# Key/value and query units with tokens on partitions, head norms and rotary inside the units

## The edit

The three units get the tokens as the stationary operand (`act_a`, `act_b` in blocks of 128) and 512 weight columns as the moving one, so that queries, keys and values come out with tokens on partitions and values need no turning. The sum of squares of a head is then an accumulation along the row on the scalar engine; the inverse root is a power on GpSimd; rotary acts along rows, with the gains multiplied into its tables. Keys are normalised before they are turned; the inverse root of a query goes into the scale of the softmax. Keys are worked on during the first query unit, the first four query heads during the second, the last four during attention. The 16 modulation tiles that lay in the key/value unit (8) and the first query unit (8) lie in the key/value unit; the 8 of the second query unit are spread over both query units. The second weight group of the convolution unit is split (`lo`) in attention step 10.

```diff
+            def gemm_tokens(u, tiles, ready=None, late_mid=None):
+                for kg in range(4):
+                    pe.wait_ge(hi_done, u * 4 + (kg + 1))
...
+                    for bank, src, t in tiles:
+                        for kc in range(4):
+                            k = 4 * kg + kc
+                            for a in (0, T):
+                                mm = pe.matmul(bank, src[:, k, a + t:a + t + P], w_hi[:, kg % 2, kc * 512:kc * 512 + 512],
+                                               start=(k == 0 and a == 0), stop=False)
+                    mm.then_inc(hi_used, 1)
+                    pe.wait_ge(lo_done, u * 4 + (kg + 1))
+                    for bank, src, t in tiles:
+                        for kc in range(4):
+                            k = 4 * kg + kc
+                            mm = pe.matmul(bank, src[:, k, t:t + P], w_lo[:, kg % 2, kc * 512:kc * 512 + 512],
+                                           start=False, stop=(k == 15))
...
+                    if kg == 2 and late_mid:
+                        late_mid()
...
-            gemm(U_KV, act_a, (normed, 0, 2), with_ctx=True, first=True)
-            with pe.Fori(0, 2) as m:
-                gemm(m + U_Q, act_a)
...
+            gemm_tokens(U_KV, [(acc[0], act_a, 0), (acc[1], act_a, P), (acc[2], act_b, 0), (acc[3], act_b, P)], (normed, 0, 2))
+            gemm_tokens(U_Q, [(aux[0], act_a, 0), (aux[1], act_a, P)], late_mid=turn_keys)
+            gemm_tokens(U_Q + 1, [(aux[2], act_a, 0), (aux[3], act_a, P)], late_mid=lambda: turn_queries(0, acc[2:4]))
...
             for i in range(2 * N_Q):
+                if i == 6:
+                    pe.wait_ge(qt_copied, 4)
                 if i + 2 < 2 * N_Q:
                     scores(i + 2)
+                if i == 4:
+                    turn_queries(1, aux[2:4])
                 turn(i)
```

On the vector engine:

```diff
+ATTN_TILES = (4, 5, 7, 8, 9, 11, 13, 15)
...
+            def rotated(val, tmp, cos, sin, heads, squared):
+                for half in range(2):
+                    o = tmp.rearrange("p (h a f j) -> p h a f j", h=heads, a=2, f=2)[:, :, :, half, :]
+                    i = val.rearrange("p (h a f j) -> p h a f j", h=heads, a=2, f=2)[:, :, :, 1 - half, :]
+                    t = sin.rearrange("p (a f j) -> p a f j", a=2, f=2)[:, :, half, :].unsqueeze(1)
+                    mark = own.done(TT(o, i, t.to_broadcast([P, heads, 2, 32]), ALU.mult))
+                dve.wait_ge(hsq_ready, squared)
+                own.wait(mark)
+                by_head = val.rearrange("p (h d) -> p h d", h=heads)
+                own.wait(own.done(TT(by_head, by_head, cos.unsqueeze(1).to_broadcast([P, heads, P]), ALU.mult)))
+                return TT(val, val, tmp, ALU.add)
...
+            body(U_KV, lambda: None, keys, mod=0, tiles=EIGHT + [(1, i) for i in range(8)], mid=head_tables, slots=EARLY)
+            body(U_Q, lambda: None, first_queries, mod=2, tiles=EIGHT[0:4], mid=keys_scaled, slots=EARLY)
+            body(U_Q + 1, lambda: None, None, mod=2, tiles=EIGHT[4:8], mid=lambda: query_scales(0), slots=EARLY, closing=True)
...
                 largest(i)
                 if i:
                     normalize(i - 1)
-                if i % 2:
-                    mod_tiles([(MU_ATTN, i // 2)], NARROW)
+                if i in (2, 3):
+                    queries(1, i - 2)
+                if i == 3:
+                    head_var(2)
+                if i == 6:
+                    query_scales(1)
+                if i == 10:
+                    lo(U_CONV, 1)
+                if i in ATTN_TILES:
+                    mod_tiles([(MU_ATTN, ATTN_TILES.index(i))], NARROW)
```

`queries(m, tt)` waits for the copy of 128 tokens by 4 heads and calls `rotated` on it; `keys` does so for the latent keys, `keys_scaled` multiplies keys with their inverse roots, `head_tables` forms four tables by four multiplications of 256 columns. On the scalar engine:

```diff
+            def query_squares(m, tt):
+                act.wait_ge(psum_full, 4 * (U_Q + m) + 2 * tt + 2)
+                if m:
+                    act.wait_ge(qt_full, 2)
+                f(q_tok[:, tt, :], aux[2 * m + tt][:, :], ACT.Copy).then_inc(psum_free, 2)
+                act.wait_ge(psum_free, 4 * (U_Q + m) + 2 * tt + 2)
+                for h in range(4):
+                    head_squares(m + 1, 4 * tt + h, q_tok[:, tt, h * P:h * P + P])
...
+            body(U_KV, key_squares)
+            body(U_Q, lambda: (query_squares(0, 0), query_squares(0, 1)), turned=keys_turned)
+            body(U_Q + 1, turned=lambda: queries_turned(0, acc[2:4]))
...
             for i in range(2 * N_Q):
                 exponent(i)
+                if i < 2:
+                    query_squares(1, i)
+                if i == 5:
+                    queries_turned(1, aux[2:4])
```

More of the change, by code:

```diff
@@ L87 @@
 for _name, _n in (("c", 16), ("c_ctx", 16), ("mod_b", 192), ("mix_g", 32), ("ffn_g", 32), ("final_g", 16),
-                  ("q_norm", 1), ("k_norm", 1), ("ev_conv", 24), ("od_conv", 144), ("od_conv_b", 48),
+                  ("ev_conv", 24), ("od_conv", 144), ("od_conv_b", 48),
                   ("skip", 16), ("f_b1", 1), ("f_freq", 1), ("f_b2", 1), ("minus_t", 4)):
@@ L105 @@
 NORM_STEPS = (17, 34, 51, 119, 136, 204)
-ROT_INDEX = {0: 0, 2: 1, 3: 2, 4: 3, 5: 4}
 TWO_PI_PARTS = (6.28125, 0.0019350051879882812, 3.0199159795074593e-07)
@@ L214, in bass_dit_kernel @@
         inv = late[:, :].rearrange("p (r t) -> p r t", r=4)
-        rope = late
         fh = late[0:FHID, 0:2 * T].rearrange("p (i t) -> p i t", i=2)
@@ L236, in bass_dit_kernel @@
         probT = scr[:, 5120:7168].rearrange("p (i k t) -> p i k t", i=2, k=4)
-        vT = scr[:, 5120:6144].rearrange("p (g s) -> p g s", g=N_KV)
-        hsq = scr[:, 4096:5120].rearrange("p (i s) -> p i s", i=2)
-        diag = scr[:, 6144:7168].rearrange("p (i s) -> p i s", i=2)
+        cos_q, sin_q, g_q, g_k = late[:, 0:2 * P], late[:, 2 * P:4 * P], late[:, 4 * P:6 * P], late[:, 6 * P:8 * P]
+        cos_k, sin_k = scr[:, 5120:5120 + 2 * P], scr[:, 5120 + 2 * P:5120 + 4 * P]
+        upper = early_b[:, 8:16, :].rearrange("p k t -> p (k t)")
+        k_tok = upper[:, 0:1024].rearrange("p (b n) -> p b n", b=4)
+        k_tmp = upper[:, 1024:1536].rearrange("p (b n) -> p b n", b=2)
+        sq_dump = upper[:, 1536:2560].rearrange("p (i d) -> p i d", i=8)
+        q_tok = upper[:, 2560:3584].rearrange("p (b n) -> p b n", b=2)
+        q_tmp = upper[:, 3584:4096]
         c_blk = scr[:, 4096:5120].rearrange("p (f t) -> p f t", f=4)
@@ L249, in bass_dit_kernel @@
         NARROW = [m_raw[:, i % 2, :] for i in range(4)]
-        def pair(n):
-            return kT[:, :, n * T:n * T + T] if n < 2 else qT[:, 2 * n - 4:2 * n - 2, :]
         u_blk = scr[:, 0:1024].rearrange("p (f t) -> p f t", f=4)
@@ L299, in bass_dit_kernel @@
         x_done = sem("x_done")
-        ctx_full = sem("ctx_full")
-        ctx_free = sem("ctx_free")
         dve_s = sem("dve_s")
@@ L340, in bass_dit_kernel @@
         hsq_ready = sem("hsq_ready")
-        hsum_full = sem("hsum_full")
         hvar_ready = sem("hvar_ready")
         hroot_ready = sem("hroot_ready")
[L344 to L350, removed]
+        k_raw = sem("k_raw")
+        k_ready = sem("k_ready")
+        kt_full = sem("kt_full")
+        kt_copied = sem("kt_copied")
+        q_ready = sem("q_ready")
+        qt_full = sem("qt_full")
+        qt_copied = sem("qt_copied")
         s_full = sem("s_full")
@@ L405, in mod_tiles, with unit @@
                         .then_inc(m_landed[i % 4], 16)
-            def unit(u, w, row, col, own=(), before=(), first=False, slots=WIDE, old=None):
+            def unit(u, w, row, col, own=(), before=(), first=False, slots=WIDE, old=None, rest=2):
                 for kg in range(4):
@@ L418, in unit @@
                     if kg < 2:
-                        mod_tiles(before[2 * kg + 4:2 * kg + 6], old or slots)
+                        mod_tiles(before[rest * kg + 4:rest * kg + rest + 4], old or slots)
                     else:
@@ L445, in _ @@
             unit(U_KV, ev_w_in, 0, ATTN_W, mods(0), first=True, slots=EARLY)
-            unit(U_Q, ev_w_in, 0, 0, mods(1), mods(0), slots=EARLY)
-            unit(U_Q + 1, ev_w_in, 0, 512, mods(2), mods(1), slots=EARLY)
+            unit(U_Q, ev_w_in, 0, 0, mods(2)[0:4], mods(0) + mods(1), slots=EARLY, rest=6)
+            unit(U_Q + 1, ev_w_in, 0, 512, mods(2)[4:8], slots=EARLY)
             def mix_mods(n):
@@ L456, in _ @@
                              .rearrange("(c p) n -> p c n", p=P)).then_inc(landed[kg], 16)
-                if kg < 2:
-                    mod_tiles(mods(2)[2 * kg + 4:2 * kg + 6], EARLY)
             mod_tiles(mods(MU_ATTN), NARROW)
@@ L510, in _, with gemm @@
         def _(pe):
-            def gemm(u, rhs, ready=None, with_ctx=False, mid=None, first=False, opening=False, closing=False, banks=acc):
+            def gemm(u, rhs, ready=None, mid=None, first=False, opening=False, closing=False, banks=acc):
                 def product(part, kg, ft, kc, a):
@@ L517, in product @@
                     start, stop = k == 0 and part == "hi" and a == 0, k == 15 and part == "lo"
[L518 to L521, removed]
```

(170 more changed lines are left out.)

## The program it belongs to

```python
pl = modulate(x, norm_mix_g[l], sh1, sc1) @ w_in
hc = modulate(xc, norm_mix_g[l], csh1, csc1)
pc = hc @ w_in[:, KV_LO:KV_HI]                         # context: keys and values alone
k_c, v_c = attn_kv(pc, ev_k_norm[e], None)             # context keys: no rotary
k_l, v_l = attn_kv(pl[..., KV_LO:KV_HI], ev_k_norm[e], rope)
q_l = attn_q(pl[..., :ATTN_W], ev_q_norm[e], rope)     # 8 heads of 128, 2 key/value heads
...
# attn_q, attn_kv: rms_norm over each head's 128 values times a gain, then the axial rotary
out = jnp.stack([x1 * cs - x2 * sn, x2 * cs + x1 * sn], axis=-2)
# latent_attention, per head
p = jax.nn.softmax(s * d ** -0.5, axis=-1)             # over 256 latent and 256 context keys
```

## The kernel as it stood

| | |
|---|---|
| median of three runs | 2461.99 us (2461.99 to 2464.33) |
| span of the profiled execution | 2461.7 us |
| PE busy over the span | 2365.8 us (96%) |
| DVE busy | 1827.1 us (74%) |
| ACT busy | 1020.7 us (41%) |
| key/value unit | 150.4 to 198.3 us |
| query units | 198.3 to 244.4 us |
| values turned, head norms, rotary | 244.4 to 279.3 us |
| attention | 279.3 to 324.3 us |
| load of one modulation tile (512 KB), issue to landing | 6.5 us (median of 180) |

### Profiler output for the unedited kernel

One profiled execution on the slowest core, in us unless ns is written; L12 is line 12 of the kernel. 1 busy time (PEld: TensorE's weight loads), 2 busy tenths in 40 slices (PEclk: granted clock), 3 DMA queues, 4 the chain that ended last, 5 costly groups with the idle time before them and its releaser, 6 DMA issues. The chain is left out here.

```text
span 2461.7 us, 37186 instructions
## 1 busy us (share of the span) xinstructions
PE 2365.8 (96%) x14336; PEld 2055.0 (83%) x14336; DVE 1827.1 (74%) x2432; ACT 1020.7 (41%) x968; POOL 0.2 (0%) x4
## 2 busy tenths in 40 slices
PE   5989799998999999999989999999899999999998
PEld 2369478887888888888889989999788888888887
DVE  3557769998888888888888777775878655665565
ACT  3532334444444444444443233234444444444444
POOL 0000000000000000000000000000000000000000
PEclk7799899999999999999999999999999999999999
DMA  9887178896888888888875566555677555555552
GB/s 345 303 320 280 48 277 325 334 341 252 307 290 312 314 305 306 298 313 316 300 256 189 206 222 216 201 190 203 231 282 268 185 189 204 187 174 194 199 187 104
DMA packets 266041, 613.80 MB, mean 249 GB/s; under 512 B 12208, under 2 KB 12336, under 8 KB 265456
## 3 DMA queue, kind: packets, MB, share of 16 engines
q1 hardware_dynamic: 260992, 602.08, 68.6%
q10 hardware_dynamic: 4912, 9.77, 1.1%
HBM read 605.51 MB, written 6.29 MB: 249 GB/s over the span
## 5 line engine op out<-in xcount | busy, mean ns | idle before, releaser
L891 DVE TENSOR_TENSOR w_lo<-w_raw,w_hi 128x2048 fp32r<-128x2048 f32 x372 | 849.1, 2289 | 252.7 <-ACT w_hi L1411 237.9
L1411 ACT ACTIVATE w_hi<-w_raw 128x2048 fp32r<-128x2048 f32 x372 | 709.7, 1912 | 572.2 <-PE acc L522 187.8
L579 PE MATMUL acc<-act_a,w_hi 128*128 128x512 f32 x1216 | 293.9, 394 | 8.1 <-issue 4.5
L579 PE MATMUL aux<-act_a,w_hi 128*128 128x512 f32 x1216 | 290.1, 391 | 0.0
L579 PE MATMUL acc<-act_b,w_hi 128*128 128x512 f32 x1216 | 290.1, 391 | 0.0
L579 PEld LDWEIGHTS acc<-act_a,w_hi 128*128 128x128 f32 x1216 | 225.8, 190 | 54.5 <-issue 5.8
L522 PE MATMUL acc<-act_a,w_hi 128*128 128x256 f32 x1920 | 262.6, 287 | 7.3 <-DVE summed L931 4.3
L579 PEld LDWEIGHTS acc<-act_b,w_hi 128*128 128x128 f32 x1216 | 223.5, 188 | 43.2
L579 PEld LDWEIGHTS aux<-act_a,w_hi 128*128 128x128 f32 x1216 | 223.4, 188 | 43.3
L522 PEld LDWEIGHTS acc<-act_a,w_hi 128*128 128x128 f32 x1920 | 248.4, 195 | 10.8 <-issue 4.5
L579 PE MATMUL aux<-act_b,w_hi 128*128 128x512 f32 x1024 | 244.3, 391 | 0.0
(11 more groups left out here) (163 smaller groups left out, 1986.1 us busy)
## 6 DMA issues: line engine op xcount, KB each, us to landing
w_raw<-ffn_w SPq DMA_DIRECT2D x256, 1024.0 KB, 7.2
m_raw<-mod_rest SPq DMA_DIRECT2D x180, 512.0 KB, 6.5
scr<-mod_rest SPq DMA_DIRECT2D x140, 512.0 KB, 7.0
w_raw<-od_w_in SPq DMA_DIRECT2D x48, 1024.0 KB, 8.1
w_raw<-ev_w_in SPq DMA_DIRECT2D x36, 1024.0 KB, 9.2
w_raw<-mod_first SPq DMA_DIRECT2D x32, 1024.0 KB, 8.8
w_raw<-ev_w_out SPq DMA_DIRECT2D x16, 1024.0 KB, 9.7
w_raw<-od_w_out SPq DMA_DIRECT2D x16, 1024.0 KB, 5.2
```

The source lines that it names most:

```text
L579: return pe.matmul(banks[:, ft, :], w_hi[:, kg % 2, kc * 512 + ft * P:kc * 512 + ft * P + P], rhs[:, k, :], start=(k == 0), stop=False)
L891: TT(w_lo[:, kg % 2, :], w_raw[:, kg, :], w_hi[:, kg % 2, :].bitcast(F32), ALU.subtract)\
L1411: return act.activation(out_, in_, func, **kw)
```

## Expected

The tensor engine fills the units, then waits 34.9 us on a chain paced mostly by the vector engine; attention is a chain with no engine full. 2462.0 - 33.4 - 4.3 + 9.5 = 2434 us, range 2427 to 2443.

## On the chip

Faster: a run takes 1.2% less time than it did.

| | before | after |
|---|---|---|
| median, us | 2462.8 | 2432.32 (2431.13 to 2434.37, four runs) |
| ratio of after to before | | 0.988, 95% interval 0.9868 to 0.9891 |
| span of the profiled execution, us | 2461.7 | 2432.6 |

What follows compares the result with a forecast made beforehand.

Steps and rivals of the forecast that it cites:

- The stage that vanishes: Between query units and attention: nearly all of the 34.9 us leaves the path, 1.5 us of wait stays; about -33.4 us.
- The units: Key/value and two query units: streaming 512 instead of 256 columns per matmul shortens 24 batches, 4.00 to 3.82 us; about -4.3.
- Attention: In attention: rotating the second four heads, the weight split and delayed first exponentials add +9.5 us.
- the three operations: In attention: two rotations of about 2.3 us each, one per token tile, and the weight split of 2.3 us.
- The other 2.6 us of its term: At attention's start: the scalar engine's eight squares and two copies delay the first exponentials; part of the +9.5 us.
- Room for sixteen tiles in the key/value unit: Key/value unit: 19.6 us of idle vector engine fits eight more modulation tiles (10.4 us) and the tables (2 us).
- The outcome that it named against itself: Key/value unit: sixteen tiles through four slots take 104 us against 46, total about 2490 us; chance of slower 0.04.

## Looking back

### Why the prediction was right

The forecast was 2434 us, in a range of 2427 to 2443; it came to 2432.32. Its three terms came to -33.1, -5.3 and +8.15 us, together 2 us more than foretold; untouched code, 1.1 us longer in the profiled execution, hides part of that in the total. The main cause is the one it named: the 34.9 us in which head norms and rotary stood alone between the query units and attention are gone from the path, and attention pays 8.15 us for the part of the work that moved into it.

**The stage that vanishes (-33.4 foretold).** The prediction took nearly all of it off, with 1.5 us of copies and turns left before the first scores. The stage fell from 34.92 us to nothing; the first scores start with the end of the last unit. The turns are paid inside the units instead: with keys and first queries handled behind the units, the two query units took 43.52 us instead of 45.34, so 1.8 us. Net -33.1, close to the term, in another place. What the prediction did not separate is why the stage could go. With the new operations for keys and the first four heads put back in a row behind the units, the stage took 15.55 us and the kernel 2447.83: 15.55 us went because the work runs beside matmuls. The other 19.4 us are the last four heads, which moved into attention (4.6 us, an estimate from the time that the first four took in that row), and shorter work, which is some 15 us by that estimate and which no run isolates. The prediction had the vector engine set the pace of the old stage for the most part. That holds from 259.88 us on (busy for 17.5 of 19.4 us), not before (5.65 of 15.5), where the tensor engine summed the squares over partitions, one column at a time:

```profile
248.08 9.06 PE L742 MATMUL aux<-tab,scr 128*128 128x1 f32 x48 [1.31 <-ACT scr L1411]
```

In the new form these sums are accumulated by the scalar engine along the row.

**The units (-4.3 foretold).** This term was too small by 1 us: with the turns taken out the three units fell by 5.3 us (47.95 + 46.10 before, 45.24 + 43.52 with the work behind them). The prediction compared the lengths of two batches, 4.00 us in a query unit against 3.82 in the convolution unit, where the operands have another order. From one pass to the next it is 3.84 us before (a pass of 32 matmuls starts at 203.75 us, the next as in this line):

```profile
207.59 2.08 PE L522 MATMUL acc<-act_a,w_lo 128*128 128x256 f32 x16
```

After, 16 matmuls start at 200.19 us and the next pass at 203.82, 3.63 us later. That is 120 ns for a matmul of 256 columns and 227 ns for one of 512: two of 256 cost 13 ns more than one of 512. The Trainium skill, TensorE: Matmul & The Clock Gate, section "Wait — 56ns, not 53.3ns?", gives a warm matmul its columns at 2.4 GHz and about 2.5 ns more; by that the estimate would be 16 times 2.5 ns, 0.04 us per batch. These matmuls, which load a new stationary operand each, show 0.21 us, and the measurement decides.

**Attention (+9.5 foretold, +8.15 measured).** The mechanism was right for the vector engine's work, and the size 1.35 us too large. One rotation of 128 tokens by four heads on DVE after the change, between two waits for the scalar engine (start, length):

```profile
245.57 0.16 DVE L1232 RECIPROCAL hstat<-hstat 128x1 f32<-128x1 f32 x1 [0.43 <-ACT scr L1451]
...
246.17 0.76 DVE L1158 TENSOR_TENSOR early_b<-early_b,late 128x256 f32<-128x256 f32 x2
247.03 0.69 DVE L1162 TENSOR_TENSOR early_b<-early_b,late 128x512 f32<-128x512 f32 x1
247.76 0.69 DVE L1163 TENSOR_TENSOR early_b<-early_b 128x512 f32<-128x512 f32 x1
248.37 0.68 DVE L1226 TENSOR_REDUCE hstat<-aux 128x1 f32<-128x512 f32 x1
...
259.25 0.42 DVE L1237 TENSOR_TENSOR act_b<-acc,act_b 128x256 fp32r<-128x256 f32 x1 [1.93 <-ACT act_b L1451]
```

A rotation takes 2.20 us (246.17 to 248.37), and there are two; DVE works through both, up to 257.3 us, without a wait. With the squares and rotation of the last four heads left out, attention fell by 4.7 us, to 48.45. The weight split is worth 1.75 us in its step: with it moved back behind the last query unit the stretch from the row maximum of step 10 to that of step 12 (counted from 0) fell from 6.61 to 4.86. That makes 6.5 us of the three operations for which the prediction took 6.9. The other 2.6 us of its term, for first exponentials held up by the scalar engine's squares and copies, had no row behind them. The first three row maxima came no later than before, and the squares show in a wait of DVE of 0.43 us ahead of the first rotation. What the scalar engine costs beyond that comes later: a wait of DVE of 1.93 us, as it is late after the copies of the turned heads. From the row maximum of step 5 to that of step 6 it takes 4.94 us where it took 3.42, and this stays when squares and rotation are left out. Against these stand two things that the prediction left out. Attention no longer begins at a low clock: over the whole stage the granted clock is 1.00 where it was 0.96, and the row maximum of the second step starts 1.9 us after the first scores where it took 2.8. And the first two modulation tiles come later: the third step's maximum starts 1.2 us sooner than before, counted from the first scores, of which 0.9 are the same as in the second. These parts are read one by one; they overlap and are not a sum.

The Trainium skill, VectorE: DVE Perf Modes, section "The TRN2 errata", gives a single-precision add of two tensors (N + 151) / 0.96 ns, by which the estimate is 691 ns for 512 elements and 424 ns for 256; the trace agrees, with 692 and 424 ns for the adds that close a rotation.

**Room for sixteen tiles in the key/value unit.** The prediction counted 19.6 us of idle DVE there and 12.4 us of tiles and tables to fit in. It held: DVE's busy time rose from 28.41 to 38.36 us and the unit did not grow. The outcome that it named against itself, sixteen tiles arriving too slowly one after another and 2490 us, did not come about: the loads were late three times, by 4.5 us in sum, and DVE had done the last tile in time to wait for PE (the fourth bracket) before the weight split that follows the unit:

```profile
177.97 1.22 DVE L903 SCALAR_TENSOR_TENSOR m_raw<-m_raw,wide 128x1024 f32<-128x1024 f32 x1 [0.67 <-DMA m_raw<-mod_rest]
...
182.23 1.23 DVE L903 SCALAR_TENSOR_TENSOR scr<-scr,wide 128x1024 f32<-128x1024 f32 x1 [3.03 <-DMA scr<-mod_rest]
...
191.00 1.23 DVE L903 SCALAR_TENSOR_TENSOR scr<-scr,wide 128x1024 f32<-128x1024 f32 x1 [0.75 <-DMA scr<-mod_rest]
...
195.02 2.29 DVE L895 TENSOR_TENSOR w_lo<-w_raw,w_hi 128x2048 fp32r<-128x2048 f32 x1 [2.40 <-PE acc L620]
```

Nor was the move needed for the units' gain: with eight tiles in each unit again, the key/value unit took 45.20 us and the two query units 45.34, as with sixteen in the first (one run, 2437.09 us; of its attention's 1.9 us more, 0.25 come from the last tile, which delays the first row maximum, and 1.7 from a stretch at a lower clock).

### What to carry to other kernels

A chain between two dense stages can be worth nearly all of its length (here 33.1 of 34.9 us) if its work can run on engines that idle beside the matmuls. Put the new work once in a row to see how much is overlap (here 15.55 us); the rest (19.4) is shorter work only as far as no part was moved elsewhere, as four heads were here. Work moved into a stage that is itself a chain through the vector engine cost there what it takes (4.4 us of operations left out, 4.7 us of stage), although that engine was busy for 34.4 of the stage's 45.0 us before. Compare stages, not totals, when the difference sought is under 2 us: the untouched rest of this kernel varied by 3 us.

### What the runs showed of the hardware

Closing the gap also kept TensorE's clock up. With the stage in a row the granted clock over its 15.55 us was 0.61, and four score matmuls behind it took 3.75 us where they took 1.88 without it; by that attention was 1.1 us late from its first row maximum on. Even inside attention the clock can dip, with or without the gap: in the kernel with the work in a row, and in those with the split moved back and with eight tiles in each unit (each run once), the granted clock fell to its lower level (0.50 from 268 to 270 us in the one with the split moved back) after a wait of PE of 2.1 to 2.2 us. Eight matmuls of 256 columns took 3.2 to 3.5 us there instead of 1.9, and attention 1.7 us more. The changed kernel has the same waits and no dip in its trace; what decides between them stays open.
